# Four norms of the first block: sums in column strips, root and reciprocal on a quarter of the columns, spread back by short products

### What does this kernel compute?

```python
q = rms_norm(pq.reshape(B, L, DIFF_HEADS, 2, DIFF_HEAD_DIM), qn_g)     # heads of 64
k = rms_norm(pk.reshape(B, L, DIFF_HEADS, 2, DIFF_HEAD_DIM), kn_g)
kk = kk / jnp.maximum(jnp.sqrt(jnp.sum(kk * kk, axis=-1, keepdims=True)), 1e-12)   # unit keys, heads of 64
return (rms_norm(o, subln_g) * (1 - lam_init)).reshape(B, L, DIFF_V_WIDTH)         # head norm, heads of 128
```

### Which lines change?

The sums go into four strips of 32 partitions: strip `g` holds a quarter of the columns, and in it 16 partitions for either head of 64 (`blk[:, 48:80]`). Root and reciprocal run on a quarter of the columns. Eight products (`head_spread`) with 64 copies of a column of the unit matrix bring the reciprocals back into a bank, from which VectorE reads them. The order in the rounds moves: `rwkv_tile(2x+1)` comes before the product by `perm64`, `shift(2x+1)` before the rotation, all four `unit_keys` into rounds 4 to 7. The head norm takes one root and one reciprocal for all four heads, and spreads them by four products behind the four slabs.

```diff
+            def head_sums(src, n):
+                j = job("act")
+                for g in range(4):
+                    last = mm(banks[j[0]][32 * g:32 * g + 32, 0:n // 4], blk[:, 48:80], src[:, g * n // 4:(g + 1) * n // 4],
+                              True, True)
+                done(j, last)
+                return gave["act"]
+            def head_spread(src, n):
+                j = job("dve")
+                for g in range(4):
+                    for hh, h in enumerate(HALVES):
+                        row = 32 * g + 16 * hh
+                        last = mm(banks[j[0]][h, g * n // 4:(g + 1) * n // 4], ident[:, row:row + 1].broadcast_to((P, 64)),
+                                  src[:, 0:n // 4], True, True)
+                done(j, last)
...
             for x in range(8):
                 n = SEQ if x < 4 else T
                 pe.wait_ge(S("qk_sq"), x + 1)
-                j = job("act")
-                last = mm(banks[j[0]][:, 0:n], blk, qk_sq[:, x % 2, 0:n], True, True)
-                done(j, last)
-                rooted.append(gave["act"])
+                rooted.append(head_sums(qk_sq[:, x % 2, :], n))
                 for g in round_tiles(x):
                     modulation(g)
                 rwkv_tile(2 * x)
+                pe.wait_ge(S("qk_inverse"), x + 1)
+                head_spread(rs2[:, x % 2, :], n)
+                if x >= 4:
+                    pe.wait_ge(S("kk_sq"), x - 3)
+                    keys_rooted.append(head_sums(e1 if x % 2 == 0 else e2, T))
+                rwkv_tile(2 * x + 1)
                 pe.wait_ge(S("qk_normed"), x + 1)
                 src = q_in[:, x, :] if x < 4 else k_in[:, x - 4, LAT]
                 j = job("dve")
                 last = mm(banks[j[0]][:, 0:SEQ], C("perm64"), src, True, True)
                 done(j, last)
                 if x >= 4:
-                    jt = x - 4
-                    pe.wait_ge(S("kk_sq"), jt + 1)
-                    j = job("act")
-                    last = mm(banks[j[0]][:, :], blk, e1 if jt % 2 == 0 else e2, True, True)
-                    done(j, last)
-                    keys_rooted.append(gave["act"])
-                rwkv_tile(2 * x + 1)
+                    pe.wait_ge(S("kk_inverse"), x - 3)
+                    head_spread(e3 if x % 2 == 0 else e4, T)
...
+            j = job("act")
             for h in range(4):
-                marks["diffnorm"][h] = dict(gave)
                 pe.wait_ge(S("diff_sq"), h + 1)
-                j = job("act")
-                last = mm(banks[j[0]][:, 0:SEQ], ones, w1b[:, h, :], True, True)
-                done(j, last)
+                last = mm(banks[j[0]][32 * h:32 * h + 32, 0:SEQ], ones[:, 0:32], w1b[:, h, :], True, True)
+            done(j, last)
             for h in range(4):
                 second_slab(AT_NORM + h)
+            pe.wait_ge(S("head_inverse"), 1)
+            for pair_of in range(2):
+                j = job("dve")
+                for x in range(2):
+                    h = 2 * pair_of + x
+                    last = mm(banks[j[0]][:, x * SEQ:(x + 1) * SEQ], ident[:, 32 * h:32 * h + 1].broadcast_to((P, P)),
+                              dstd[:, 0, :], True, True)
+                done(j, last)
...
             # ScalarE: the roots of the rounds run on n // 4 columns, and for the heads
-            for h in range(4):
-                b = a.take()
-                a.given(f(dstd[:, h, :], b[:, 0:SEQ], ACT.Sqrt, bias=eps_c[:, 0:1], scale=1.0 / P))
+            b = a.take()
+            a.given(f(dstd[:, 0, :], b[:, 0:SEQ], ACT.Sqrt, bias=eps_c[:, 0:1], scale=1.0 / P))
...
             # VectorE
+            def keys_inverse(jt):
+                dve.wait_ge(back["act"], marks["keys_rooted"][jt])
+                r = (e3 if jt % 2 == 0 else e4)[:, 0:P]
+                v.does(ts(r, r, 1e-12, None, MAX))
+                v.signals(V.reciprocal(r, r), "kk_inverse")
+
             def unit_keys(jt):
-                dve.wait_ge(back["act"], marks["keys_rooted"][jt])
-                r = e3 if jt % 2 == 0 else e4
-                v.does(ts(r, r, 1e-12, None, MAX))
-                v.does(V.reciprocal(r, r))
-                v.signals(tt(KK[:, jt, :], KK[:, jt, :], r, MUL), "kk_unit")
+                b = v.take()
+                v.given(tt(KK[:, jt, :], KK[:, jt, :], b[:, :], MUL))
...
-                v.does(V.reciprocal(r, r))
-                v.signals(stt(out=src, in0=src, scalar=Q("q_norm_g" if x < 4 else "k_norm_g"), in1=r,
-                              op0=MUL, op1=MUL), "qk_normed")
+                v.signals(V.reciprocal(r, r), "qk_inverse")
...
                 shift(2 * x)
+                b = v.take()
+                v.gives(stt(out=src, in0=src, scalar=Q("q_norm_g" if x < 4 else "k_norm_g"), in1=b[:, 0:n],
+                            op0=MUL, op1=MUL))
+                dve.nop().then_inc(S("qk_normed"), 1)
+                if 2 * x + 1 < NRW:
+                    shift(2 * x + 1)
+                if x >= 4:
+                    keys_inverse(x - 4)
                 rotate(lat, C("cos64"), C("sin64"), pads[2][:, 0:SEQ], "rotated")
-                if x in (5, 6):
-                    unit_keys(x - 5)
+                if x >= 4:
+                    unit_keys(x - 4)
                 if x == 6:
                     keys_squared(3)
-                if 2 * x + 1 < NRW:
-                    shift(2 * x + 1)
```

More of the change, by code:

```diff
@@ L1043, in _ @@
             attention("diff", diff_pairs(), second_slab)
-            marks["diffnorm"] = {}
+            j = job("act")
             for h in range(4):
-                marks["diffnorm"][h] = dict(gave)
                 pe.wait_ge(S("diff_sq"), h + 1)
-                j = job("act")
-                last = mm(banks[j[0]][:, 0:SEQ], ones, w1b[:, h, :], True, True)
-                done(j, last)
+                last = mm(banks[j[0]][32 * h:32 * h + 32, 0:SEQ], ones[:, 0:32], w1b[:, h, :], True, True)
+            done(j, last)
+            marks["heads_rooted"] = gave["act"]
             for h in range(4):
                 second_slab(AT_NORM + h)
+            pe.wait_ge(S("head_inverse"), 1)
[6 more added lines that the diff above has]
+                done(j, last)
             pe.wait_ge(S("lora_in"), 2)
@@ L1723, in _ @@
                 b = a.take()
+                n //= 4
                 a.gives(f(rs2[:, x % 2, 0:n], b[:, 0:n], ACT.Sqrt, bias=eps_c[:, 2:3] if x < 4 else eps_c[:, 0:1],
@@ L1732, in _ @@
                     b = a.take()
-                    a.given(f(e3 if jt % 2 == 0 else e4, b[:, :], ACT.Sqrt))
+                    a.given(f((e3 if jt % 2 == 0 else e4)[:, 0:P], b[:, 0:P], ACT.Sqrt))
             def second_slab(i):
@@ L1978, in _ @@
             dve.wait_ge(S("params_in"), 32)
+            v.does(ts(Q("subln_g"), Q("subln_g"), 1 - LAM_INIT, None, MUL))
             def modulation(g):
@@ L2148, in keys_squared @@
                 v.signals(tt(e, KK[:, jt, :], KK[:, jt, :], MUL), "kk_sq")
-            def unit_keys(jt):
-                dve.wait_ge(back["act"], marks["keys_rooted"][jt])
-                r = e3 if jt % 2 == 0 else e4
-                v.does(ts(r, r, 1e-12, None, MAX))
-                v.does(V.reciprocal(r, r))
-                v.signals(tt(KK[:, jt, :], KK[:, jt, :], r, MUL), "kk_unit")
+            def keys_inverse(jt):
[3 more added lines that the diff above has]
+                v.signals(V.reciprocal(r, r), "kk_inverse")
+            def unit_keys(jt):
+                b = v.take()
+                v.given(tt(KK[:, jt, :], KK[:, jt, :], b[:, :], MUL))
+                dve.wait_ge(back["dve"], v.n_back)
+                dve.nop().then_inc(S("kk_unit"), 1)
             def shift(m):
@@ L2179, in _ @@
                 lat = q_in[:, x, :] if x < 4 else k_in[:, x - 4, LAT]
-                r = rs2[:, x % 2, 0:n]
+                r = rs2[:, x % 2, 0:n // 4]
                 dve.wait_ge(back["act"], marks["qk_rooted"][x])
-                v.does(V.reciprocal(r, r))
-                v.signals(stt(out=src, in0=src, scalar=Q("q_norm_g" if x < 4 else "k_norm_g"), in1=r,
-                              op0=MUL, op1=MUL), "qk_normed")
+                v.signals(V.reciprocal(r, r), "qk_inverse")
                 for g in round_tiles(x):
@@ L2232, in _ @@
             v.signals(V.memset(small[:, LM + 5:LM + 6], 0.0), "diff_evac")
+            dve.wait_ge(back["act"], marks["heads_rooted"])
+            v.signals(V.reciprocal(dstd[:, 0, :], dstd[:, 0, :]), "head_inverse")
             for h in range(4):
[L2234 to L2240, removed]
+                second_slab(AT_NORM + h)
+            for pair_of in range(2):
+                b = v.take()
+                for x in range(2):
+                    h = 2 * pair_of + x
+                    normed = stt(out=att_out[:, h, :], in0=w1a[:, h, :], scalar=Q("subln_g"),
+                                 in1=b[:, x * SEQ:(x + 1) * SEQ], op0=MUL, op1=MUL)
+                    if x == 0:
+                        v.signals(normed, "heads_normed")
```

(5 more changed lines are left out.)

### What does the profiler show before the change?

One profiled execution on the slowest core, in us unless ns is written; L12 is line 12 of the kernel. 1 busy time (PEld: TensorE's weight loads), 2 busy tenths in 40 slices (PEclk: granted clock), 3 DMA queues, 4 the chain that ended last, 5 costly groups with the idle time before them and its releaser, 6 DMA issues.

```text
span 2246.0 us, 39238 instructions
## 1 busy us (share of the span) xinstructions
PE 2149.9 (96%) x16042; PEld 1505.5 (67%) x16042; DVE 1141.6 (51%) x2438; ACT 468.7 (21%) x1062; POOL 0.2 (0%) x4
## 2 busy tenths in 40 slices
PE   7999998999989999999999999989999999999998
PEld 4554476998874333333344677478888887779998
DVE  4047797544333222121233557177777763647785
ACT  3010442544121000000011147120110001541110
POOL 0000000000000000000000000000000000000000
PEclk8999998999999999999999999999999999999999
DMA  9264755000655999999981220223345343123442
GB/s 393 81 235 177 268 200 226 4 4 4 257 211 203 417 422 422 422 422 422 422 367 38 75 75 2 75 75 150 129 171 206 113 188 131 57 76 132 169 169 76
DMA packets 59908, 431.67 MB, mean 192 GB/s; under 512 B 6640, under 2 KB 6896, under 8 KB 8048
## 3 DMA queue, kind: packets, MB, share of 16 engines
q1 hardware_dynamic: 57600, 416.31, 47.2%
q10 hardware_dynamic: 2160, 13.22, 1.5%
HBM read 428.45 MB, written 1.05 MB: 191 GB/s over the span
## 4 chain that ended last, share of the span: by engine, by line
PE 81%; DMA 9%; DVE 8%; ACT 1%; issue 1%; SPq 0%; ACTq 0%; DVEq 0%
PE bank L657 78%; DMA arena<-in_w 8%; PE bank L836 1%; DVE bank L2067 1%; DMA ring<-in_w 1%; DVE arena L2088 1%; DVE normed L2023 0%; DMA arena<-in_xin 0%; DVE arena L2289 0%; PE bank L1143 0%; PE bank L1157 0%; DVE arena L2294 0%; DVE small L2063 0%; DVE arena L2330 0%; PE bank L1380 0%
## 5 line engine op out<-in xcount | busy, mean ns | idle before, releaser
L657 PE MATMUL bank<-arena 64*64 64x64 f32 (+9 forms) x8950 | 871.0, 299 | 21.4 <-DMA arena<-in_w 6.2
L657 PEld LDWEIGHTS bank<-arena 64*64 64x64 f32 (+4 forms) x8950 | 625.4, 153 | 234.3 <-issue 184.2
L657 PE MATMUL bank<-normed,ring 128*128 128x256 f32 (+3 forms) x1984 | 512.5, 417 | 10.7 <-DVE normed L2042 5.5
L657 PEld LDWEIGHTS bank<-normed,ring 128*128 128x128 f32 (+1 forms) x1984 | 354.5, 195 | 156.7 <-issue 115.8
L657 PE MATMUL bank<-ring,arena 128*64 128x512 f32 (+1 forms) x1000 | 208.9, 604 | 13.9 <-DMA ring<-in_w 12.3
L657 PE MATMUL bank<-arena,ring 128*128 128x256 f32 (+1 forms) x1136 | 214.8, 339 | 4.1 <-DVE arena L2816 3.6
L657 PEld LDWEIGHTS bank<-arena,ring 128*128 128x128 f32 x1136 | 184.2, 191 | 22.7 <-DVE arena L2816 4.2
L657 PEld LDWEIGHTS bank<-ring,arena 128*64 128x64 f32 (+1 forms) x1000 | 62.3, 132 | 148.8 <-issue 113.5
L2578 DVE TENSOR_TENSOR arena<-arena,bank 128x512 f32<-128x512 f32 x68 | 46.6, 685 | 131.0 <-PE bank L657 129.0
L1929 ACT ACTIVATE arena<-arena 128x256 f32<-128x256 f32 (+1 forms) x88 | 32.0, 364 | 344.0 <-DVE arena L2813 217.2
L657 PE MATMUL bank<-normed,arena 128*128 128x256 f32 (+2 forms) x424 | 83.6, 340 | 0.0
(11 more groups left out here) (401 smaller groups left out, 1772.3 us busy)
## 6 DMA issues: line engine op xcount, KB each, us to landing
ring<-in_w SPq DMA_DIRECT2D x297, 1024.0 KB, 6.9
arena<-in_w SPq DMA_DIRECT2D x97, 1024.0 KB, 17.3
arena<-in_xin ACTq DMA_DIRECT2D x3, 1024.0 KB, 6.2
arena<-in_nab ACTq DMA_DIRECT2D x1, 2048.0 KB, 8.6
con<-in_con ACTq DMA_DIRECT2D x1, 1280.5 KB, 13.6
sw<-in_sw ACTq DMA_DIRECT2D x1, 1280.0 KB, 8.8
sw<-in_sw ACTq DMA_DIRECT2D x1, 1168.0 KB, 19.6
sw<-in_w SPq DMA_DIRECT2D x1, 1024.0 KB, 12.5
```

The source lines that it names most:

```text
L657: return nc.tensor.matmul(o, l, r, start=start, stop=stop, **kw)
```

### How fast was the old version?

| | |
|---|---|
| median of three runs | 2243.79 us |
| profiled execution | 2247.81 us, of which 2246.0 us are the span |
| TensorE busy, of the span | 2149.9 us (96%) |
| VectorE / ScalarE busy | 1141.6 us (51%) / 468.7 us (21%) |
| chain that ended last | TensorE 81%, DMA 9%, VectorE 8%, ScalarE 1% |
| mean granted clock of TensorE | 0.982 of 2.4 GHz |

### What was expected?

TensorE's list was taken to bound the rounds. 1.5 + 2.5 + 10.2 + 4.2 - 0.2 - 2.3 = +15.9 us on the median of 2243.79 gave 2259.7 us, range 2250.5 to 2267.

### Did it help?

New time over old: 1.0088, so slower.

The changed kernel takes 2263.95 us (median of 6 runs, 2259.26 to 2264.99) against 2243.65 (6 runs, 2238.91 to 2245.96): ratio 1.0088, 95% interval 1.0075 to 1.0102. That is 20.3 us more; 15.9 were forecast. The profiled execution took 2264.12 us, its span 2262.3.

A forecast was written before the change was run, and what follows sets the result against it.

The forecast's parts named there:

- The three stops: Rounds 4 to 6: TensorE stands 3.4 us each at kk_inverse behind VectorE's shifts, maximum and reciprocal; +10.2 us (9.7 to 11.0).
- Rival 3: Rounds 4 to 6: keys' inverse ready in time, no stops or clock loss; +1.5 us remain, 2245.3 us; chance 0.07.
- three places: From 120 to 300 us TensorE waits only for last normed key 1.7, last rotation 1.4, lora_in 2.3 us.
- The clock: Behind each stop of rounds 4 to 6: about half clock for some 3 us, 1.4 us each; +4.2 us (0 to 5.0).
- rival 1: Rounds 4 to 6: the clock holds through the stops; +11.7 us, 2255.5 us; chance 0.18.
- Sums and spreads: TensorE's shorter strip sums against new spread products: +1.5 us in rounds 0 to 3, +2.5 us in rounds 4 to 6.
- Round 7: Round 7's slabs to the attention: 11.15 us before, some 10.95 after; -0.2 us (-0.5 to +0.5).
- The head norm: Behind the attention: fewer roots, TensorE's hole filled, low clock gone, ScalarE's sigmoids earlier; -2.3 us (-3.5 to -0.4).
- Rival 2: Behind the attention: the head norm gives nothing back, low stretch stays or another replaces it; 2261.6 us; chance 0.15.
- The sum: Whole kernel: all terms together +15.9 us, median 2259.7 us, 0.7% slower; chance 0.60.
- three things that would have proved me wrong: TensorE not standing at kk_inverse, stops costing under 2 us each, or rounds' lost time back by the scan's start.

The follow-up runs named there:

- the first experiment: Changed kernel with the keys' maximum and reciprocal moved ahead of shift(2x+1) in VectorE's list (inverse first): 2248.89 us, ratio 1.0024.
- filled stop: Changed kernel with four idle products of 512 columns ahead of the wait for the keys' inverse in rounds 4 to 6: 2258.34 us, ratio 1.0068.
- the load early: Kernel before with only the head norm's part, plus a one-column root ahead of the head root to load ScalarE's table: 2241.84 us, ratio 0.9992.

### Why was the prediction right?

- **The three stops** were the step that decided, and they stand where and for the reason forecast: three waits of 3.23 us at `kk_inverse`; by round 4 of the table a stop costs 3.36 us, three of them 10.1, where 10.2 was forecast (its 3.4 each is a little up from its own 198.2 - 194.86 = 3.34). VectorE's list was right to the piece: 2.35 us of shifts, 0.23 and 0.95. Rival 3 (the inverse in time) is what the first experiment built; it came to 2248.89 us where I had 2245.3, so the price of the stops was right and that of the rest was not.
- **One reading of the earlier trace rows** was too narrow: TensorE waits for the other two engines not only at three places. Three waits in the attention, 1.7 us in sum, stand in the same view (L836, shown above). They are 1.8 us in the changed kernel, so no term hung on it.
- **The clock** fell behind all three stops, as forecast against rival 1: 4.6 to 4.8 us by the traces, 5.6 by the medians, 4.2 forecast. The Trainium skill's TensorE: Matmul & The Clock Gate, section "HAM oscillation — how this bites in real kernels", had the stops of a series each pay half of the throttled time; that gave 4.95. The runs here come near it: the slabs behind the three stops take 1.63, 1.49 and 1.42 us longer than 1.83. My 1.4 had put part of the slow stretch on the stop itself; almost none of it lay there.
- **Sums and spreads** are the mis-sized term: 1.5 + 2.5 = 4.0 us forecast. To compare it with the table, round 7's sum, which the forecast has in round 7's term, is taken in (0.67 less: 3.3). Measured with the inverse first: 1.91 + 3.33, less 0.39 for round 0's sum, which lies ahead of the first slabs: 4.85. It is 1.5 us more. The pieces were right: a spread of 256 columns 0.61 us (128.23 to 128.84; 0.65 forecast), a spread and a strip sum of 512 together 1.37 (205.72 to 207.09; 1.37 forecast). What I left out is what the new products do to their neighbours: a tile of 512 columns ahead of a spread takes 7.07 us to the next start instead of 6.97, the one behind it 6.97 instead of 6.86, and a strip sum of 512 columns behind `perm64` 0.40 and not 0.28 (0.88 from 176.99 to 177.87, less 0.48). That makes 0.1 to 0.5 us in each of the seven rounds, together the 1.5. That a change of the products' shape is the reason is likely from where the extra time stands, but no run varied the shape alone.
- **Round 7** from its slabs on: +0.56 us with quick slabs and a clock that held (filled stop), against +0.47 forecast in the same terms. The multiplication that reads the spread from PSUM takes 480 ns at 256 columns in the changed kernel (L2221), against 484 from SBUF. VectorE: DVE Perf Modes in the Trainium skill, section "⚠️ The TRN2 errata — SBUF-src ops pay a fixed extra latency per instruction", would have added 0.06 us (an estimate from its table). The runs do not show them.
- **The head norm** gave 1.74 us up to the eight slabs (94.30 for 96.04), 2.3 forecast. Rival 2, that it gives nothing back, falls by the traces; the medians can't decide it. Right: the hole was filled but for 0.33 us, the low stretch behind it went, and ScalarE's run of sigmoids starts earlier. Wrong in size: I had moved the end of the roots by the three that went, 1.2 us, and had not seen that the table load would then wait 0.75 us for the common bank: the root ends 0.26 us earlier, counted from the attention's start (37.20 for 37.46). With the load early the same stretch gains 2.24.
- **The sum.** To the eight slabs: 20.70 - 0.39 - 1.74 = 18.6 us against 15.9, so 2.7 of the 4.4 us that the forecast fell short are named above, nearly all of them misses to the same side. The remaining 1.7 lie within the interval of the ratio (16.8 to 22.9 us) and within the spread of the stretch ahead of the scan. Of the three things that would have proved me wrong, none happened; time lost in the rounds did not come back by the scan's start.

### What carries over to other kernels?

Shortening an engine's work is worth nothing where another engine is busy all the time, and worth less than nothing if the shorter form puts products on the busy one: here 16 us of VectorE's time saved in the rounds (80.4 to 64.1) came with 5.7 us more in all even without a stop. Before a wait is put into the bound engine's list, write down the other engine's list up to the signal, and move what the signal needs ahead of what can come later; two lines were worth 15 us. Where VectorE does end last, as in round 7, look for work to move out of it rather than to rewrite.

### What I had not expected of the hardware

- A table load of ScalarE waits for what the activation behind it waits for: 0.75 us for the sums (275.80), and none when another activation of that function stands ahead of the wait (275.64).
- In the kernel with the inverse first, round 7's waits of 1.15 and 0.60 us were followed by a granted clock of 0.60, and the spread of 512 columns took 1.98 us to be done instead of 1.09. The changed kernel had waits of 1.15 and 0.61 at the same place and its spread took 1.09; 1.69 and 1.38 us before the change had kept the clock too. What decides between them no run here tells; the price was 1.1 us.
- The same stretch of the same kernel, TensorE's eight slabs to the scan, differed by 0.9 us between two executions, and what lies behind it by 3.2 us, while the 96.04 us ahead of it repeated to the hundredth.
